# A two-layer decoder step: squares added on GpSimd, the router's two experts by max and max_index, semaphores shared

**Profiler page.** One profiled execution on the slowest core, in us unless ns is written; L12 is line 12 of the kernel. 1 busy time (PEld: TensorE's weight loads), 2 busy tenths in 40 slices (PEclk: granted clock), 3 DMA queues, 4 the chain that ended last, 5 costly groups with the idle time before them and its releaser, 6 DMA issues.

```text
span 1542.2 us, 18204 instructions
## 1 busy us (share of the span) xinstructions
PE 1255.0 (81%) x7483; PEld 688.0 (45%) x7486; DVE 499.5 (32%) x1190; ACT 191.6 (12%) x423; POOL 43.3 (3%) x102
## 2 busy tenths in 40 slices
PE   9999999999997566586574899999994864855857
PEld 6664444577654233133141446877542322322323
DVE  4767776550232022022021124620520220211212
ACT  2253222210200000000000312100200000000002
POOL 2121100000000000000000000000000000000000
PEclk9999999999999898888798999999998988878889
DMA  8239999989379999999999947461899999999996
GB/s 256 96 120 346 377 408 384 365 277 377 113 292 427 428 426 428 428 428 429 428 428 424 393 160 246 143 273 55 348 429 427 427 428 428 428 429 428 428 427 266
DMA packets 80566, 534.00 MB, mean 346 GB/s; under 512 B 6968, under 2 KB 24568, under 8 KB 46264
## 3 DMA queue, kind: packets, MB, share of 16 engines
q1 hardware_dynamic: 77560, 528.19, 84.6%
q10 hardware_dynamic: 2312, 4.20, 0.8%
q0 software_dynamic: 624, 0.62, 0.2%
HBM read 493.50 MB, written 39.49 MB: 346 GB/s over the span
## 4 chain that ended last, share of the span: by engine, by line
PE 59%; DMA 32%; DVE 5%; issue 2%; ACT 1%; SPq 1%; DVEq 0%; ACTq 0%
DMA arena<-in_moe_w_up 30%; PE bank L1073 15%; PE bank L1547 10%; PE bank L1580 5%; PE bank L1743 4%; PE bank L1713 4%; PE bank L1593 3%; PE bank L1219 2%; PE bank L1520 2%; PE bank L1428 2%; PE bank L1437 2%; PE bank L1557 1%; DMA arena<-in_moe_w_down 1%; SPq L494 1%; PE bank L1257 1%
## 5 line engine op out<-in xcount | busy, mean ns | idle before, releaser
L1547 PE MATMUL bank<-arena,hT 128*32 128x512 f32 x2048 | 275.3, 698 | 220.3 <-DMA arena<-in_moe_w_up 178.8
L1547 PEld LDWEIGHTS bank<-arena,hT 128*32 128x32 f32 x2048 | 75.7, 126 | 407.6 <-issue 406.9
L2174 DVE TENSOR_TENSOR arena<-arena,bank 64x512 f32<-64x512 f32 x32 | 22.1, 691 | 570.4 <-ACT arena L926 570.4
L1580 PE MATMUL bank<-arena 128*32 128x512 f32 x1024 | 127.6, 636 | 21.7 <-DVE arena L2178 20.7
L1073 PE MATMUL bank<-arena 128*128 128x288 f32 x512 | 127.8, 409 | 0.0
L1073 PE MATMUL bank<-hT,arena 128*128 128x288 f32 x448 | 114.1, 409 | 0.0
L926 ACT ACTIVATE arena<-bank 64x512 f32<-64x512 f32 x32 | 18.9, 589 | 737.6 <-PE bank L1547 737.6
L1073 PEld LDWEIGHTS bank<-arena 128*128 128x128 f32 x512 | 96.2, 190 | 30.8 <-issue 3.5
L1520 PE MATMUL bank<-arena 128*128 128x128 f32 (+1 forms) x768 | 99.2, 282 | 0.9 <-DVE arena L2149 0.9
L2021 DVE SCALAR_TENSOR_TENSOR arena<-arena,bank 128x512 f32<-128x512 f32 x128 | 86.7, 740 | 39.0 <-PE bank L1437 38.8
L1520 PEld LDWEIGHTS bank<-arena 128*128 128x128 f32 (+1 forms) x768 | 90.4, 190 | 19.4 <-issue 12.7
(11 more groups left out here) (389 smaller groups left out, 1105.6 us busy)
## 6 DMA issues: line engine op xcount, KB each, us to landing
arena<-in_moe_w_gate SPq DMA_DIRECT2D x60, 2048.0 KB, 30.9
arena<-in_moe_w_up SPq DMA_DIRECT2D x60, 2048.0 KB, 33.4
arena<-in_moe_w_down SPq DMA_DIRECT2D x56, 2048.0 KB, 25.2
arena<-in_state_mlstm_C SPq DMA_DIRECT2D x32, 1024.0 KB, 8.4
out_C_s<-arena SPq DMA_DIRECT2D x32, 1024.0 KB, 10.7
arena<-in_cmlp_w_in SPq DMA_DIRECT2D x8, 2048.0 KB, 17.6
arena<-in_mlstm_w_up SPq DMA_DIRECT2D x7, 2048.0 KB, 12.6
arena<-in_moe_w_down SPq DMA_DIRECT2D x12, 1024.0 KB, 14.5
```

The lines of the kernel that those rows point to most:

```text
L1547: ins = mm(B[j][CAP * i:CAP * i + CAP, :], xq[h][:, k, CAP * e:CAP * e + CAP], w[i][:, k, :], start=(k == 0), stop=(k == KD - 1), skip_gro ...
L1580: ins = mm(B[4 + c][r:r + CAP, :], hxT[:, j, 64 * f + CAP * e:64 * f + CAP * e + CAP], w[e][:, f, 512 * c:512 * c + 512], start=(f == 0), ...
```

**Old kernel.**

- median of 3 runs: 1547.61 us (1544.09 to 1551.18)
- profiled execution: 1543.88 us, span 1542.2 us
- TensorE busy: 1255.0 us, 81% of the span
- VectorE busy: 499.5 us, 32%
- ScalarE busy: 191.6 us, 12%
- GpSimd busy: 43.3 us, 3%
- DMA, share of its engines, 864.6 to 936.0 us (norm, first projections): 1.05, then 0.41 from 879.3 us
- DMA in the mixer, 936.0 to 1078.5 us: 0.63, then 0.45 from 1010 us
- TensorE busy in 879.30 to 936.00 us: 56.70 of 56.70 us
- TensorE busy in 1078.5 to 1090.5 us (router of layer 1): 9.95 of 12.00 us

**Reference program.**

```
def rms_norm(x, g, eps=1e-6):                       # x: tokens x 1024
    y = x * rsqrt(mean(x * x, axis=-1) + eps);  return y * g
# every layer: x += mixer(rms_norm(x)); x += hier_moe(rms_norm(x))
def hier_moe(x):                                    # 4 groups of 8 experts
    g_prob = softmax(x @ w_rg + b_rg);  g_w, g_idx = top_k(g_prob, 1)
    e_sel  = logits of the 8 experts of the chosen group
    e_top, e_idx = top_k(e_sel, 2);  e_w = softmax(e_top) * g_w
    return sum over the two experts of e_w * (silu(x @ gate) * (x @ up)) @ down
```

**Change tried.** Three things are done. ScalarE's eight squares are added by GpSimd, in seven operations on the same buffer, and TensorE takes one product by ones of the sum. The router finds the two best experts by VectorE's max (eight largest values) and max_index (their places), one token tile at a time, and makes the two masks by comparing the places with a row of numbers. The semaphores "iota", "cv_stored" and "m_stored" are folded into "consts" and "small_stored".

```diff
             sp.wait_ge(s("nums_mm"), H)
-            sp.wait_ge(s("cv_stored"), 128)
+            sp.wait_ge(s("small_stored"), 16 * 10)
...
             for i in range(2):
                 pool.wait_ge(s(f"n_stored{i}"), 32)
-            pool.wait_ge(s("m_stored"), 32)
             pool.wait_ge(s("gates_pe"), 2)
...
+            for k in range(1, KD):
+                pool.wait_ge(s("sq"), KD + k + 1)
+                if k > 1:
+                    pool.wait_ge(s("sq_sum"), k - 1)
+                pool.tensor_tensor(sqx[:, 0, :], sqx[:, 0, :], sqx[:, k, :], ALU.add).then_inc(s("sq_sum"), 1)
             pool.wait_ge(s("ws_out"), 2)
...
                 if n == 0:
-                    act.wait_ge(s("cv_stored"), 128)
+                    act.wait_ge(s("small_stored"), 16 * 10)
...
-            def sum_squares(n, k):
-
-                pe.wait_ge(s("sq"), KD * (n - 1) + k + 1)
-                ins = mm(B[7][:, 0:NT], ones[:], (hT, sqx)[n == 2][:, k, :], start=(k == 0), stop=(k == KD - 1),
-                         skip_group_check=True)
-                if k == KD - 1:
-                    ins.then_inc(s("ss"), 1)
...
                 if n == 0:
                     pe.wait_ge(s("moe_add"), last * (2 * KD) + 2 * KD - 2)
-                    for k in range(KD):
-                        sum_squares(2, k)
+                    pe.wait_ge(s("sq_sum"), KD - 1)
+                    mm(B[7][:, 0:NT], ones[:], sqx[:, 0, :], start=True, stop=True).then_inc(s("ss"), 1)
...
-                    pe.wait_ge(s("consts"), 11)
+                    pe.wait_ge(s("consts"), 15)
...
-                    dve.wait_ge(s("iota"), 4)
+                    dve.wait_ge(s("consts"), 14)
...
-                idx32 = bj(iota32, NE)
-                first_max(M0, le, rmax, idx32, NE)
-                link(stt(le, M0, -2.0e30, le, ALU.mult, ALU.add))
-                first_max(M1, le, t1, idx32, NE)
+                for j in range(3):
+                    ins = dve.max(top8[:, j, :], le[:, j, :])
+                link(ins)
+                for j in range(3):
+                    ins = dve.max_index(place8[:, j, :], top8[:, j, :], le[:, j, :])
+                link(ins)
+                link(copy(ix6.rearrange("p (n j) -> p j n", j=3), place8[:, :, 0:2]))
+                link(tt(M01, ix6.rearrange("p (n j) -> p n j", j=3).unsqueeze(3).to_broadcast([P, 2, 3, NE]),
+                        iota32.unsqueeze(1).unsqueeze(1).to_broadcast([P, 2, 3, NE]), ALU.is_equal))
                 tt(Mb, M0, M1, ALU.add).then_inc(s("router_dve"), 1)
 
                 tt(lg, lt[:, :, 0:G], bc(gmax, G), ALU.subtract)
-                tt(diff, t1, rmax, ALU.subtract).then_inc(s("router_dve"), 1)
-                link(tt(tmp6, M01, iota32.unsqueeze(1).unsqueeze(1).to_broadcast([P, 2, 3, NE]), ALU.mult))
-                link(dve.tensor_reduce(ix6, tmp6.rearrange("p n j e -> p (n j) e"), AX.X, ALU.add))
+                tt(diff, top8[:, :, 1], top8[:, :, 0], ALU.subtract).then_inc(s("router_dve"), 1)
```

More of the change, by code:

```diff
@@ L631, in _ @@
                 c0, r0 = DH * k, 32 * k
-                pool.dma_start(O["conv_p"][0, 0][:, c0:c0 + DH], cvout[r0:r0 + 3]).then_inc(s("cv_stored"), 16)
-                pool.dma_start(O["conv_s"][0].rearrange("b c n -> (b c) n")[:, c0:c0 + DH], cvout[r0 + 3:r0 + 27])                     .then_inc(s("cv_stored"), 16)
+                pool.dma_start(O["conv_p"][0, 0][:, c0:c0 + DH], cvout[r0:r0 + 3]).then_inc(s("small_stored"), 16)
+                pool.dma_start(O["conv_s"][0].rearrange("b c n -> (b c) n")[:, c0:c0 + DH], cvout[r0 + 3:r0 + 27])                     .then_inc(s("small_stored"), 16)
             pool.wait_ge(s("gates_dve"), 5)
             pool.dma_start(O["m_p"][0].rearrange("o h -> h o"), rows[32:36, NPROMPT - 1:NPROMPT],
-                           allow_slow_non_contiguous=True).then_inc(s("m_stored"), 16)
+                           allow_slow_non_contiguous=True).then_inc(s("small_stored"), 16)
             pool.dma_start(O["m_s"][0].rearrange("b h -> h b"), rows[32:36, NPROMPT + 3:NT:SB],
-                           allow_slow_non_contiguous=True).then_inc(s("m_stored"), 16)
+                           allow_slow_non_contiguous=True).then_inc(s("small_stored"), 16)
             for h in range(H):
@@ L659, in _ @@
                 pool.wait_ge(s(f"n_stored{i}"), 32)
-            pool.wait_ge(s("m_stored"), 32)
             pool.wait_ge(s("gates_pe"), 2)
             pool.iota(iota, [[1, QUAD]], base=0, channel_multiplier=0,
-                      allow_small_or_imprecise_dtypes=True).then_inc(s("iota"), 1)
+                      allow_small_or_imprecise_dtypes=True).then_inc(s("consts"), 1)
             pool.iota(iota32, [[1, NE]], base=0, channel_multiplier=0,
-                      allow_small_or_imprecise_dtypes=True).then_inc(s("iota"), 1)
+                      allow_small_or_imprecise_dtypes=True).then_inc(s("consts"), 1)
             pool.iota(thr8, [[CAP, 8]], base=CAP, channel_multiplier=0,
-                      allow_small_or_imprecise_dtypes=True).then_inc(s("iota"), 1)
+                      allow_small_or_imprecise_dtypes=True).then_inc(s("consts"), 1)
             pool.iota(place0[:, 0:1], [[1, 1]], base=0, channel_multiplier=1,
-                      allow_small_or_imprecise_dtypes=True).then_inc(s("iota"), 1)
+                      allow_small_or_imprecise_dtypes=True).then_inc(s("consts"), 1)
+            for k in range(1, KD):
[3 more added lines that the diff above has]
+                pool.tensor_tensor(sqx[:, 0, :], sqx[:, 0, :], sqx[:, k, :], ALU.add).then_inc(s("sq_sum"), 1)
             pool.wait_ge(s("ws_out"), 2)
@@ L2082, in moe @@
                 diff, ediff = rt[:, 340:343], rt[:, 343:346]
-                t1, t2 = rt[:, 346:349], rt[:, 349:352]
-                rmax, rmin = rt[:, 352:355], rt[:, 355:358]
+                t2 = rt[:, 349:352]
+                rmin = rt[:, 355:358]
+                top8 = v3(358, 8)
+                place8 = rt[:, 600:624].bitcast(mybir.dt.uint32).rearrange("p (j n) -> p j n", j=3)
                 lt = v3(400, 36)
```

**Predicted.** TensorE was taken to bound the kernel between the layers, and its filler products to limit the routers' gain. The terms were 2.8 + 1.1 = 3.9 us, 1547.6 to 1543.7 us, 8 times in 10 between 1538 and 1549.5 us.

**Outcome.** The kernel needs nearly the same time, 0.25% less.

The changed kernel took 1543.3 us in the median of 22 runs (1539.01 to 1548.34), the kernel before 1547.41 us in 22 runs beside it. The ratio is 0.9975 with a 95% interval of 0.9966 to 0.9983: 3.9 us gained, between 2.6 and 5.3.

A forecast was written before the change was run, and what follows sets the result against it.

The forecast's parts named there:

- the first term: Norm between the layers: TensorE, with two passes for sixteen, goes on at 876.5 us instead of 879.3, 2.8 us saved.
- the second: Both routers: VectorE is freed over a microsecond, but no more than 0.55 us comes through per layer, 1.1 us for both.
- the hole of 0.56 us: Router of the kernel before: TensorE's idle wait for Mb behind its filler products, taken as the bound on each router's gain.

**Why the prediction was right in its sum and not in its terms.**

The time was forecast at 1543.7 us, a quarter of a per cent less, and came out at 1543.3 us, ratio 0.9975 (0.9966 to 0.9983). The main cause is the one that was argued. Between the layers TensorE does two passes of the sum of squares instead of sixteen, though it waits 1.50 us for GpSimd; that is worth 1.66 us. And TensorE counts each token's place within its expert 0.7 us earlier in each router, which with a small second gain is worth 0.81 us a layer. Together that is 3.28 us. But the first term was too large and the second too small, and the two misses partly cancel. That the timed runs gave 3.9 us (2.6 to 5.3), the forecast's very sum, is therefore luck in part.

*The norm was forecast at 2.8 us and gave 1.66.* The step that failed is the length of GpSimd's chain of seven additions. An addition of 288 elements was put at 0.70 us, between 0.45 for 128 and 1.05 for 512, and the handover at 0.1 us. The trace has 0.79 us and 0.14 us, 0.94 us from start to start. The chain also started 0.84 us behind ScalarE's first square and not 0.7, and TensorE took the sum up 0.15 us after the last addition ended (881.19 to 881.34 us). That the one product left would wait for GpSimd was right: with seven more additions on GpSimd the stage took 6.51 us more, and the whole kernel 8.2 us more (about 2.5 either way) than the changed one.

*The routers were forecast at 0.55 us each and gave 0.81.* The step was the right one: VectorE saves more than TensorE, held by its filler products, can use. From the end of the operation that applies the group mask to Mb, the mask that marks each token's two experts, VectorE needs 1.93 us in the second router (1086.41 to 1088.34 us). It needed 3.50 (1083.81 to 1087.31), for eleven operations of 0.25 to 0.26 us, 0.29 us from start to start, and the last one that makes Mb. In the kernel before the stretch begins at the end of this row:

```profile
1083.55 0.26 DVE L2119 TENSOR_TENSOR arena<-arena 128x96 f32<-128x96 f32 x1
```

Of the 1.57 us saved only what the fillers leave comes through. With 5 fillers for 13, TensorE waited for VectorE again and each router was 0.84 to 0.85 us shorter still. The size was off because the hole of 0.56 us was taken at its word. It is counted from the end that the profile gives for the last filler, and in the changed kernel the first count starts at 1089.25 us, 0.16 us before that end (1086.42 + 2.99 = 1089.41). From the end of the mixer the count starts after 8.05 us instead of 8.77: the hole was worth 0.72 us.

*Two operations behind Mb, which the change takes out, were forecast to add nothing to the gain, and added 0.09 us to it in each router.* From the first count to the first gather the second router takes 3.06 us where it took 3.15. In the kernel before, the timeline shows the second of the two, a reduction, beside the counts:

```profile
1087.70 0.33 PE L1509 MATMUL bank<-arena,onesb 128*128 128x32 bf16 x3
1087.76 0.35 DVE L2131 TENSOR_REDUCE arena<-arena 128x6 f32<-128x192 f32 x1
...
1088.15 0.35 DVE L2134 TENSOR_TENSOR arena<-arena,bank 128x192 f32<-128x192 f32 x1
```

The counts stood at 1088.03 us, the reduction ran to 1088.11, and VectorE took the counts up at 1088.15, 0.12 us late. In the changed kernel it takes them up at 1089.95 us, 0.04 us after they stand (1089.91). So the two ran beside TensorE's counts for the most part, not wholly.

*That what a router gains reaches the end is shown in part.* With 41 fillers for 13 each router took 6.1 us more, and the kernel 13.5 us more (about 3.7 either way) than the changed one, against 12.2 us from the two stages. The transfers of the second layer's weights start again 8.1 us behind the first gather in every kernel that was profiled, and the stretch in which they stand still fell from 4.0 us to 3.2 with the change, so they move with the router. The timed gain, at least 2.6 us, is also more than the norm's 1.66. But with 5 fillers for 13 the routers were 1.7 us shorter still, and the timed runs showed no further gain, nor did they exclude it (1543.41 us, about 2.5 either way against the changed kernel). In the profile the first expert stage was 2.5 us longer, its last 30 us at a granted clock of 0.77 against 0.89, and the second 1.8 us shorter. What brought the clock down there stays open.

*That the shared semaphores cost nothing* is borne out as far as the traces go. The first profiles had mixer 0, where the first waits for them stand, 4.7 us longer in the changed kernel, with a granted clock of 0.94 to 0.97 in three stretches and of 0.83 in a fourth. A second profile of the unchanged kernel had the first three dips and a mixer 3.5 us longer than in its first profile. The fourth was missing in two kernels that have the shared semaphores. The gMLP took 199.13 us in every kernel in which the clock held. No run has the shared semaphores alone.

**What to carry to other kernels.**

Work that leaves a busy engine for an idle one is paid by the idle engine's whole chain: take the start-to-start spacing of its operations, handover included, and check when the chain can start and when the busy engine comes free. Before a latency on one engine is shortened, see what the engine that waits has in its queue in front of the wait: here 1.57 us less on VectorE were worth 0.72, the rest was hidden behind filler products that run ahead of the wait. And when a change is worth a quarter of a per cent, compare stages that repeat to hundredths of a microsecond, since the spans of two profiled executions can differ by more the other way.

**What was not expected of the hardware.**

A hole of 7.43 us in TensorE's work, with 14 additions on GpSimd instead of 7, brought the granted clock to 0.50 and cost another 2.10 us behind it; the hole of 1.50 us in the changed kernel left it at 1.00.

GpSimd's rows mislead when they are summed: the seven additions are busy for 5.6 us in all and take 6.41 us. The Trainium skill, "Perfetto Trace Analysis", section "GPSIMD Engine Instruction", advises timing this engine by the start-to-start spacing of its instructions; the trace agrees, with 0.79 us of reported length against a spacing of 0.94.

The clock of mixer 0 differs between executions of the same program: 1.00 throughout in one profile of the unchanged kernel, 0.94 to 0.97 in three stretches in the other, and the mixer 3.5 us longer (413.77 against 417.23 us).
